# Columns read with a step of zero by TensorE, and the decay's clipped difference made by ScalarE's Relu

## What was changed

The operand that spreads a column over 128 columns is no longer written. TensorE reads the column itself with a step of zero, as the stationary operand. This is done in the scan's decay, in the rows of every norm (two products with the unit matrix moving in place of one with ones), in the norm, decay and beta of the delta rule, and in the gates of the attention. The multiplications of the unit matrix (L1467, L1639), the copies (L1619, L1621, L2420) and the gates (L1795) are gone. The difference and its bound move from VectorE to ScalarE: min(rows - cum, 0) by `tensor_scalar` becomes Relu(cum - rows), and the exponential after it takes a scale of -1. The running sums are kept with their sign.

```diff
+    def wide(column):
+        return column.to_broadcast([P, P])
...
     def rms_rows(r, bank):
-        t.wait_ge(dve, "rms_diag", r.n)
+        t.wait_ge(dve, "rms_inverse", r.n)
         t.wait_free(bank, dve, act)
-        mm(bank.buf[:, 0:T], ones, r.rows.buf, True).then_inc(pe.inc("rms_rows", r.n), 1)
+        mm(bank.buf[:, 0:P], wide(r.cols.buf[:, 0:1]), ident, True)
+        mm(bank.buf[:, P:T], wide(r.cols.buf[:, 1:2]), ident, False).then_inc(pe.inc("rms_rows", r.n), 1)
...
     def gp_scale(j, tmp, bank):
-        t.wait_ge(dve, "gp_diag", j)
+        t.wait_ge(dve, "gp_cols", j)
         t.wait_free(bank, dve, act)
-        mm(bank.buf, ones, tmp.buf[:, 512:1024], True).then_inc(pe.inc("gp_scale", j), 1)
+        for n in range(4):
+            done = mm(blk(bank.buf, n), wide(k.m1.norm_cols[:, 2 * j + n:2 * j + n + 1]), ident, n == 0)
+        done.then_inc(pe.inc("gp_scale", j), 1)
...
     def ss_decay(s, st, bank):                       # TensorE
-        t.wait_ge(act, "ss_rep", s.L, st.n)
+        t.wait_ge(dve, "m2_a", s.L)
         t.wait_free(bank, dve, act)
         for n in range(4):
-            done = mm(blk(bank.buf, n), s.rep[:, st.n % 2, n, :], tri, True)
+            done = mm(blk(bank.buf, n), wide(s.a[:, st.i, st.h0 + n:st.h0 + n + 1]), tri, True)
...
     def rms_cols(r, bank):                           # VectorE
         e.reciprocal(r.cols.buf, r.cols.buf).then_inc(dve.inc("rms_inverse", r.n), 1)
-        v.wait_ge(dve)
-        for i in range(2):
-            e.tensor_scalar(r.rows.buf[:, P * i:P * i + P], ident, r.cols.buf[:, i:i + 1], None, MUL).then_inc(
-                dve.inc("rms_diag", r.n), 1)
...
-    def fox_gate(h):
...
-    def ss_decay(s, st, bank):                       # VectorE
-        v.wait_ge(pe, "ss_decay", s.L, st.n)
-        v.wait_free(st.m, pe)
-        v.wait_ge(dve, "ss_neg_cum", s.L)
-        for n in range(4):
-            h = st.h0 + n
-            e.tensor_scalar(blk(st.m.buf, n), blk(bank.buf, n), s.neg_cum[:, st.i, h:h + 1], 0.0, ADD,
-                            MIN).then_inc(dve.inc("ss_decay", s.L, st.n), 1)
...
-    def ss_rep(s, n):                                # ScalarE
...
     def ss_decay(s, st, bank):                       # ScalarE
-        m = st.m.buf[:, :]
-        a.wait_ge(dve, "ss_decay", s.L, st.n)
-        e.activation(m, m, ACT.Exp).then_inc(act.inc("ss_exp", s.L, st.n), 1)
+        a.wait_ge(pe, "ss_decay", s.L, st.n)
+        a.wait_free(st.m, pe)
+        a.wait_ge(dve, "ss_cum", s.L)
+        for n in range(4):
+            h = st.h0 + n
+            e.activation(blk(st.m.buf, n), blk(bank.buf, n), ACT.Relu, scale=-1.0,
+                         bias=s.cum[:, st.i, h:h + 1]).then_inc(act.inc(), 1)
+        a.wait_ge(act)
+        e.activation(st.m.buf[:, :], st.m.buf[:, :], ACT.Exp, scale=-1.0).then_inc(act.inc("ss_exp", s.L, st.n), 1)
```

More of the change, by code:

```diff
@@ L494, in hybrid_mixer @@
             m.ls, m.ls_tmp = sb("ls", [P, 2, 8]), sb("ls_tmp", [P, 2, 8])
-            m.F, m.neg_ls = sb("fox_F", [P, 2, FOX_H]), sb("fox_neg_ls", [P, 4, P])
+            m.F, m.neg_ls = sb("fox_F", [P, 2, FOX_H]), sb("fox_neg_ls", [P, 2, 8])
             m.stat = sb("fox_stat", [P, FOX_H, 6])
             m.raw, m.scratch = sb("g_raw", [P, 2, 8]), sb("g_scratch", [P, 2, 8])
-            m.neg_cum, m.e_cum_tail = sb("g_neg_cum", [P, 2, 4]), sb("g_e_cum_tail", [P, 2, 8])
+            m.cum, m.e_cum_tail = sb("g_cum", [P, 2, 4]), sb("g_e_cum_tail", [P, 2, 8])
             m.beta_ecum, m.norm_cols = sb("g_beta_ecum", [P, 2, 4]), sb("g_norm_cols", [P, 16])
@@ L506, in hybrid_mixer @@
             m.cin = sb("conv_in", [P, 4, T + 3], early)
-            m.rep = mem.k[:, :, :].rearrange("p j t -> p (j t)").rearrange("p (j t) -> p j t", j=16)
             m.qn, m.kn = mem.f[:, 0:4, :], mem.f[:, 4:8, :]
@@ L512, in hybrid_mixer @@
             m.X, m.XT, m.Y = as4(c[:, 0:4, :]), as4(c[:, 4:8, :]), as4(c[:, 8:12, :])
-            m.NT = as4(m.rep[:, 0:8, :])
+            m.NT = as4(mem.k[:, 0:4, :])
             m.beta, m.a = m.raw[:, :, 0:4], m.raw[:, :, 4:8]
@@ L635, in fox_attention @@
         yield
-        self.step("fox_gate", 0)
-        self.step("fox_gate", 1)
-        yield
         for h in range(FOX_H + 2):
@@ L644, in fox_attention @@
                 m.mixed.ready[(h - 3) // 2] = [(self.dve, "fox_mixed", (h - 3) // 2)]
-            if h >= 1 and h + 1 < FOX_H:
-                self.step("fox_gate", h + 1)
             yield
@@ L716, in ssd @@
         s.stages = stages
-        self.step("ss_rep", s, 0)
-        self.step("ss_rep", s, 1)
         self.step("ss_xe", s, 0)
@@ L740, in ssd @@
             self.small.give(bank)
-            if n + 2 < len(stages):
-                self.step("ss_rep", s, n + 2)
             if i == 0 and half == 1:
@@ L770, in hybrid_mixer_2 @@
             s.cin = sb("conv_in", [P, 4, T + 3])
-            s.dt, s.a, s.neg_cum = (sb(n, [P, 2, SSM_H]) for n in ("dt", "a", "neg_cum"))
+            s.dt, s.a, s.cum = (sb(n, [P, 2, SSM_H]) for n in ("dt", "a", "cum"))
             s.dt_tmp, s.to_end, s.e_a = sb("dt_tmp", [P, 2, SSM_H]), sb("to_end", [P, SSM_H]), sb("e_a", [P, SSM_H])
@@ L776, in hybrid_mixer_2 @@
             s.cb = [sb(f"cb{i}", [P, P])[:, :] for i in range(2)]
-            s.rep = sb("rep", [P, 2, 4, P])
             s.m = Ring(f"decay{L}", [sb(f"decay{i}", [P, 512]) for i in range(2)])
@@ L1129, in gp_decay @@
     def gp_decay(i, dec, bank):
-        t.wait_ge(dve, "g_rep_a")
+        t.wait_ge(dve, "g_a")
         t.wait_free(bank, dve, act)
         for h in range(GDN_H):
-            done = mm(blk(bank.buf, h), k.m1.rep[:, 4 * i + h, :], k.const("tri64"), True)
+            done = mm(blk(bank.buf, h), wide(k.m1.a[:, i, h:h + 1]), k.const("tri64"), True)
         done.then_inc(pe.inc("gp_decay", i), 1)
@@ L1145, in gp_beta_rows @@
     def gp_beta_rows(i, dec, bank):
-        t.wait_ge(dve, "g_rep_b")
+        t.wait_ge(act, "gp_beta")
         t.wait_free(bank, dve, act)
         for h in range(GDN_H):
-            done = mm(blk(bank.buf, h), k.m1.rep[:, 8 + 4 * i + h, :], ident, True)
+            done = mm(blk(bank.buf, h), wide(k.m1.beta[:, i, h:h + 1]), ident, True)
         done.then_inc(pe.inc("gp_beta_rows", i), 1)
@@ L1249, in fox_scores @@
         rows = slice(FOX_D * half, FOX_D * half + FOX_D)
-        neg, tri2 = m.neg_ls[:, 2 * half:2 * half + 2, :], k.consts[:, 1:3, :].rearrange("p a t -> p (a t)")
+        neg0, neg1 = (wide(m.neg_ls[:, i, h:h + 1]) for i in range(2))
+        tri2 = k.consts[:, 1:3, :].rearrange("p a t -> p (a t)")
         lo, hi = bank.buf[:, 0:128], bank.buf[:, 128:384]
@@ L1253, in fox_scores @@
         t.wait_ge(dve, "fox_k")
-        t.wait_ge(dve, "fox_gate", h)
+        t.wait_ge(dve, "fox_ls")
         t.wait_free(bank, dve, act)
         mm(lo, m.q[rows, j, 0:P], m.k[rows, j, 0:P], True)
-        mm(lo, neg[:, 0, :], tri, False)
+        mm(lo, neg0, tri, False)
         mm(lo, ident, k.const("neg"), False)
         mm(hi, m.q[rows, j, P:T], m.k[rows, j, :], True)
-        mm(hi, neg[:, 0, :], tri2, False)
-        mm(hi[:, P:T], neg[:, 1, :], tri, False)
+        mm(hi, neg0, tri2, False)
+        mm(hi[:, P:T], neg1, tri, False)
         mm(hi[:, P:T], ident, k.const("neg"), False).then_inc(pe.inc("fox_scores", h), 1)
@@ L1586, in m1_gates @@
         v.wait_ge(act, "m1_softplus")
-        e.scalar_tensor_tensor(out=m.ls[:, :, :], in0=m.ls[:, :, :], scalar=0.0, in1=m.ls_tmp[:, :, :], op0=MAX,
+        e.scalar_tensor_tensor(out=m.neg_ls[:, :, :], in0=m.ls[:, :, :], scalar=0.0, in1=m.ls_tmp[:, :, :], op0=MAX,
                                op1=ADD).then_inc(dve.inc(), 1)
@@ L1591, in m1_gates @@
         v.wait_ge(dve)
-        e.tensor_scalar(m.ls[:, :, :], m.ls[:, :, :], -1.0, None, MUL).then_inc(dve.inc("fox_ls"), 1)
+        e.tensor_scalar(m.ls[:, :, :], m.neg_ls[:, :, :], -1.0, None, MUL).then_inc(dve.inc("fox_ls"), 1)
         e.scalar_tensor_tensor(out=m.a, in0=m.a, scalar=-1.0, in1=m.scratch[:, 0:1, 4:8].to_broadcast([P, 2, 4]),
@@ L1612, in gp_cum @@
         v.wait_ge(pe, "gp_cum")
-        e.tensor_scalar(m.neg_cum[:, :, :], cums[:, :, 0:4], -1.0, None, MUL).then_inc(dve.inc("g_neg_cum"), 1)
+        e.tensor_copy(m.cum[:, :, :], cums[:, :, 0:4]).then_inc(dve.inc("g_cum"), 1)
         v.wait_ge(act, "gp_cum")
@@ L1617, in gp_cum @@
             dve.inc("g_beta_ecum"), 1)
[L1618 to L1622, removed]
     def gp_v(i, bank):
@@ L1635, in gp_norm @@
         v.wait_ge(act, "gp_norm", j)
-        e.reciprocal(cols, cols).then_inc(dve.inc(), 1)
-        v.wait_ge(dve)
-        for n in range(4):
-            e.tensor_scalar(tmp.buf[:, 512 + P * n:640 + P * n], ident, cols[:, n:n + 1], None, MUL).then_inc(
-                dve.inc("gp_diag", j), 1)
+        e.reciprocal(cols, cols).then_inc(dve.inc("gp_cols", j), 1)
     def gp_scale(j, tmp, bank):
@@ L1663, in gp_decay @@
         m = k.m1
-        d = dec.buf[:, 0:512]
```

(38 more changed lines are left out.)

## The program it belongs to

```python
def rmsnorm(x, g):
    y = x * lax.rsqrt(jnp.mean(x * x, axis=-1, keepdims=True) + EPS)
    return y * g

# forgetting attention: scores[t, s] + F[t] - F[s], F = cumsum(log_sigmoid(f))
# gated delta rule, chunks of 64: decay[t, s] = exp(g_cum[t] - g_cum[s]) for s <= t

def ssd_chunked(xdt, a, bm, cm):           # Mamba-2, 32 heads, chunks of 128
    a_cum = jnp.cumsum(A, axis=2)
    diff = a_cum[:, :, :, None] - a_cum[:, :, None, :]
    decay = jnp.exp(jnp.where(causal, diff, -jnp.inf))
    cb = jnp.einsum("bclgn,bcsgn->bclsg", Cc, Bc)
    y_diag = jnp.einsum("bclsg,bclsgr,bcsgrp->bclgrp", cb, decay, X)
    ...                                    # the state of earlier chunks is added
```

## The kernel as it stood

| | before |
|---|---|
| time, median of 3 runs | 2438.5 us (2434.12 to 2438.85) |
| the profiled execution | 2437.99 us, span 2435.6 us |
| TensorE matmul busy | 2278.2 us (94%) |
| VectorE busy | 1600.2 us (66%) |
| ScalarE busy | 1195.6 us (49%) |
| chain that ended last | PE 69%, DVE 20%, ACT 8% |
| stretch 1130 to 1260 us (first scan) | PE 121.00, DVE 104.19, ACT 72.64 us busy |
| stretch 1960 to 2080 us (second scan) | PE 114.20, DVE 93.80, ACT 66.86 us busy |

### Profiler output for the unedited kernel

One profiled execution on the slowest core, in us unless ns is written; L12 is line 12 of the kernel. 1 busy time (PEld: TensorE's weight loads), 2 busy tenths in 40 slices (PEclk: granted clock), 3 DMA queues, 4 the chain that ended last, 5 costly groups with the idle time before them and its releaser, 6 DMA issues.

```text
span 2435.6 us, 42627 instructions
## 1 busy us (share of the span) xinstructions
PE 2278.2 (94%) x18610; PEld 2223.5 (91%) x18610; DVE 1600.2 (66%) x2250; ACT 1195.6 (49%) x1521; POOL 6.1 (0%) x12
## 2 busy tenths in 40 slices
PE   7998889888998999998998999999999989999997
PEld 7998789687998999998998999999999889899996
DVE  6655775465664665577777666576557787766655
ACT  5444533354544444555556544455454455654443
POOL 0000000000000000000000000000000000000000
PEclk9998899898999999999999999999999999999998
DMA  7653422243565465454344555555645543455652
GB/s 215 200 187 117 120 88 70 69 139 104 182 199 165 148 199 186 146 171 147 113 142 153 186 185 187 173 163 185 198 148 166 155 129 120 150 182 173 194 183 87
DMA packets 261673, 379.21 MB, mean 156 GB/s; under 512 B 11536, under 2 KB 146704, under 8 KB 261360
## 3 DMA queue, kind: packets, MB, share of 16 engines
q1 hardware_dynamic: 260880, 373.69, 48.4%
q0 software_dynamic: 608, 2.82, 0.3%
HBM read 375.42 MB, written 1.05 MB: 155 GB/s over the span
## 4 chain that ended last, share of the span: by engine, by line
PE 69%; DVE 20%; ACT 8%; issue 2%; DMA 1%; ACTq 0%; SPq 0%; DVEq 0%
PE acc L1026 62%; DVE w_lo L1432 7%; PE small L1026 6%; ACT w_hi L2139 2%; ACT squares L2160 1%; DVE m_x L1524 1%; DVE squares L1452 1%; DVE m_decay L2028 1%; DVE m_bc L1524 1%; ACT xn_hi L2152 1%; DVE m_conv_out L1524 1%; DVE m_conv_in L1876 0%; DMA w_raw<-w_in_dram 0%; DVE h L1485 0%; ACT m_x L2197 0%
## 5 line engine op out<-in xcount | busy, mean ns | idle before, releaser
L1432 DVE TENSOR_TENSOR w_lo<-w_raw,w_hi 128x1024 fp32r<-128x1024 f32 x708 | 852.7, 1223 | 527.2 <-ACT w_hi L2139 526.4
L1026 PE MATMUL acc<-xn_hi,w_hi 128*128 128x256 f32 x3648 | 1049.0, 288 | 52.6 <-DVE w_lo L1432 43.4
L1026 PE MATMUL acc<-xn_lo,w_hi 128*128 128x256 f32 x3648 | 1028.9, 282 | 0.0
L1026 PE MATMUL acc<-xn_hi,w_lo 128*128 128x256 f32 x3648 | 1027.8, 282 | 0.0
L2139 ACT CAST w_hi<-w_raw 128x1024 fp32r<-128x1024 f32 x708 | 724.1, 1046 | 469.0 <-PE acc L1026 451.2
L1026 PEld LDWEIGHTS acc<-xn_hi,w_hi 128*128 128x128 f32 x3648 | 703.0, 193 | 63.1 <-DVE w_lo L1432 47.7
L1026 PEld LDWEIGHTS acc<-xn_lo,w_hi 128*128 128x128 f32 x3648 | 705.4, 193 | 3.4 <-issue 2.7
L1026 PEld LDWEIGHTS acc<-xn_hi,w_lo 128*128 128x128 f32 x3648 | 701.8, 192 | 0.0
L1026 PE MATMUL acc<-g_hidden_hi,w_lo 128*128 128x256 f32 x704 | 199.3, 283 | 0.0
L1026 PE MATMUL acc<-g_hidden_hi,w_hi 128*128 128x256 f32 x704 | 199.3, 283 | 0.0
L1026 PE MATMUL acc<-g_hidden_lo,w_hi 128*128 128x256 f32 x704 | 199.3, 283 | 0.0
(11 more groups left out here) (368 smaller groups left out, 3037.2 us busy)
## 6 DMA issues: line engine op xcount, KB each, us to landing
w_raw<-w_in_dram SPq DMA_DIRECT2D x188, 512.0 KB, 3.8
w_raw<-ffn_wg_dram SPq DMA_DIRECT2D x88, 512.0 KB, 4.7
w_raw<-ffn_wu_dram SPq DMA_DIRECT2D x88, 512.0 KB, 4.0
w_raw<-ffn_wd_dram SPq DMA_DIRECT2D x88, 512.0 KB, 3.9
w_raw<-ffn_w_gate_dram SPq DMA_DIRECT2D x44, 512.0 KB, 4.8
w_raw<-ffn_w_up_dram SPq DMA_DIRECT2D x44, 512.0 KB, 4.5
w_raw<-ffn_w_down_dram SPq DMA_DIRECT2D x44, 512.0 KB, 3.8
w_raw<-m_w_out_dram SPq DMA_DIRECT2D x32, 512.0 KB, 4.3
```

The source lines that it names most:

```text
L1026: return e.matmul(out, lhs, rhs, start=start, stop=True, skip_group_check=True)
L1432: e.tensor_tensor(lo, k.raw_view(i), hi.bitcast(F32), SUB).then_inc(dve.inc("w_lo", i), 1)
```

## Forecast, written ahead of the run

TensorE was taken to bound the kernel, so only its waits count: norms 7 us, attention 2 us and scans 4 us sum to 13 us, less 2 us coming back, giving 2427.5 us, range 2419 to 2437 us.

## Timing with the edit

Change in run time: -0.67%.

The kernel after took 2418.34 us (median of 4 runs, 2415.11 to 2425.6) beside 2437.57 us before. The ratio is 0.9933, 95% interval 0.9916 to 0.9949: 12 to 21 us less, and 16 us by the middle. In a second comparison, of 5 runs with 9 of before, the same kernel came to 0.9905 (0.9876 to 0.9935). The forecast was 11 us less, 2427.5 us.

A forecast was written before the change was run, and what follows sets the result against it.

The forecast's parts named there:

- What bounds the kernel: Whole kernel: TensorE's matmuls are busy for 94% of the span, so only the places where it waits can be won.
- The scans' term: In the scans, TensorE's six waits for the decayed matrix, 11.3 us in all, would shrink by 4 us.
- The norms' term: In the norms, 14 TensorE waits, 15.5 us in all, would each lose about 0.5 us: 7 us.
- The attention's 2 us: In the attention, one 4.0 us wait ends with a gate; half of it was counted as won, 2 us.
- ScalarE's load: In the scans, ScalarE loses 19.3 us of copies and gains 128 Relus, about 38 us: a net gain of 19 us.
- The strongest way to the other side: In 34 stages, Relu and Exp not sharing a table would add 87 us of loads on ScalarE; time near 2470 us.
- What was to come back: TensorE, stalling less, would meet its waits for weights sooner, taking 2 us off the gain.

## Review

### Why the prediction was right in its direction and too small

**The size.** The forecast was 11 us less, 2427.5 us, with a range of 2419 to 2437 us. The median of 2418.34 us lies 0.7 us under that range; the middle of the ratio, 16 us less, lies inside it.

**What bounds the kernel: right.** It was said that TensorE bounds it and that only its waits can be won. TensorE's busy time stayed the same (2278.2 us before, 2276.0 us after); VectorE lost 52.3 us and ScalarE gained 21.9 us, and neither figure is the gain.

**The main cause** of the 16 us (12 to 21 us), the largest single part, is the scans, by the move of the difference and its bound from VectorE to ScalarE. With that alone, the spread copies kept, the kernel took 2422.33 us beside 2440.77 us before (ratio 0.993, 0.9911 to 0.9949), and TensorE gained 11.3 us in the two scans, as in the whole change (10.8 us and 11.2 us in two profiles). With that alone undone, the kernel took 2421.88 us beside 2412.45 us of the whole change, and the scans gained 4.3 us. Reading the columns with a step of zero in the scans alone took 0.9982 (0.9962 to 1.0001) and gained 4.0 us there, none of it on top of the move. The other parts count as well: with the move undone the kernel was still 15 us faster than the 2436.67 us before (ratio 0.994, 0.9921 to 0.9958), by the norms, by delta rule and attention, by the columns, and by what moves from one profile to another.

**The scans' term was mis-sized: 4 us forecast, 11 us measured.** It had counted a change of engine less and a lighter VectorE, against a wait of 11.3 us in all. Two things failed in it. First, what mattered was the place in the queue. At four of the six waits, which held 11.0 of the 11.3 us, VectorE's differences stood behind a `w_lo` (its low part of a weight chunk) that itself waited 2.06 us for `w_hi`, ScalarE's high part; at the first of them the running sums were there since 1146.08 us while VectorE stood idle from 1149.25 to 1151.31 us. Now the differences follow that `w_hi` directly on ScalarE, and the six waits became two, of 4.5 us in one profile of the change and 2.8 us in another. That the order did it, and not VectorE's load, is read from these timelines; no run moved the differences ahead of the `w_lo` on VectorE. Secondly, a wait can cost more than its length. Behind the first and the third wait of the first scan (3.74 and 1.77 us) TensorE's granted clock stood at 0.70 and 0.71 in the 36 large products that follow, which took 5.78 us instead of 4.33 us, and 5.79 us instead of 4.19 us; in the kernel after it was 1.00, behind a wait of 3.01 us and behind none. Half of the 6 us of the first scan is this. It is in part luck of the profiles: at the same place of the second scan a wait of 1.76 us left the clock at 1.00 in the kernel before and at 0.71 in one whose scans are the same.

**The norms' term held.** Forecast were 14 waits, 0.5 us less each, 7 us. With the norms' part alone the wait before the rows fell from 15.5 us to 8.5 us, and the kernel took 0.9978 (0.9961 to 0.9995) of the time before, 5 us less. The two products of half the width are indeed even with the one: 22.8 us busy after, 22.3 us before.

**The attention's 2 us were too few, as far as the traces tell.** The stretch of delta rule and attention gained 6.1, 8.6, 11.5 and 8.0 us in four profiles with that part of the change, and 2.8, 0.6 and 2.7 us in three without it: 8.6 against 2.0 us in the mean, so some 6 us, of which up to 1 us is the norms'. By its two parts, from the norm to the end of the delta rule's inverse it took 143.4 us in the mean of the four against 146.0 us in the three, and from there to the end of the attention 93.7 us against 98.1 us. So about 2.6 us are won in the delta rule, before the attention starts, and about 4.4 us behind its inverse, where the attention runs among the delta rule's last steps. The prediction counted nothing for the delta rule. It also passed over that the attention's plan lost a pause with its gates; with the pause put back the stretch gained 11.5 us, so its loss is not the reason. Which of the changes in the delta rule gains what stays open.

**ScalarE's load was about right.** Forecast were 0.3 us for a Relu and a net gain of 19 us; it took 368 ns, and ScalarE's busy time rose by 21.9 us. That did no harm, because ScalarE had stood idle 76 us before its exponentials, waiting for VectorE's differences, and the Relus fill that time. The Trainium skill ("ScalarE: Activation LUTs", section "Rules for kernel authors") tells to put relu on VectorE and not on ScalarE, for its speed per element, which it gives for bf16. The trace agrees that VectorE is the faster one here too, in float32, but only by 343 to 368 ns, and the move to ScalarE made the kernel faster all the same.

**The strongest way to the other side did not happen.** It was feared that Relu and Exp would load tables in turn, 87 us of them. The scans have six loads before their exponentials in both kernels, and none before a Relu: it ran ahead of the load, under the table of the sigmoid before it (Relu at 1147.47 us, load at 1148.62 us). The Trainium skill (the same page, section "Table sets: the hidden batching unit") says that cheap functions such as relu are in every set; the trace agrees.

**What was to come back** was put at 2 us. In TensorE's waits for low parts there is no sign of it, 49.9 us before and 49.6 us after, and 0.7 us came back behind each scan in the whole change. It stays open why the kernel with the Relu alone was at least 12 us faster while its scans explain 11 us. SwiGLU layers whose products the change doesn't touch differ by about 4 us between profiles: one was 4.4 us longer in the second profile of the change than in the first, and another was 3.9 us longer after the change than before, in all three profiles that have the whole of it.

### What to carry to other kernels

Look at what stands before a short instruction in its engine's queue, not only at its duration: groups of four differences of 343 ns each cost TensorE 11 us over the two scans, because they queued behind a large instruction that was itself waiting for the engine that could have made them. An engine that sits idle waiting for a result may be the cheapest place for making it, even if it is slower per element. And price a wait of TensorE with the stretch behind it: where the granted clock was down there, ending a wait of 1.77 us brought 1.6 us more behind it; where it was not, a wait of 1.76 us brought its own length only. Look at that in more than one profile, since the same wait did both.

### What the runs showed of the hardware

A column of 128 values read with a step of zero as the stationary operand took TensorE as long as a full 128x128 one: 256 products of the scans took 33.7 us busy, 274 ns each, in the kernel before and in the one after.

```profile
L1026 PE MATMUL small<-consts_sb,m_rep 128*128 128x128 f32 x256 | 33.7, 274 | 0.0
...
L1015 PE MATMUL small<-consts_sb,m_a 128*128 128x128 f32 x256 | 33.7, 274 | 0.0
```

Stretches without any wait run at two rates under the same granted clock. In the first SwiGLU layer, 60 to 120 us, TensorE was busy throughout in the kernel before and in the one after:

```profile
60.00:120.00 60.00, 60.00 (x532) 60.00 (x531) 41.08 (x45) 27.97 (x32) 0.00 (x0) 1.00 0.65 201
```

```profile
60.00:120.00 60.00, 60.00 (x512) 60.00 (x511) 38.90 (x42) 27.68 (x32) 0.00 (x0) 1.00 0.63 192
```

It started 532 products in one and 512 in the other, 4% fewer, at a granted clock of 1.00 in both; the layer took 3.9 us longer after the change. The slower rate stood in all three profiles that have the whole change (511 or 512 products) and in none of the four with a part of it (531 or 532), though the one without the scans' Relu is the same in this layer. So here it goes with the kernel. In the first layer of the second block it changed between two profiles of the same kernel, by 4.4 us. The last layer took 4.8 us less after the change, so the sum hardly moved. The cause stays open; it limits what a single pair of profiles can tell of such a kernel to some 4 us per layer, and in the last one more.
